# FFN weight loads alternate between two DMA queues in a fused transformer layer on 8 cores

**Profile.** One profiled execution on the slowest core, in us unless ns is written; L12 is line 12 of the kernel. 1 busy time (PEld: TensorE's weight loads), 2 busy tenths in 40 slices (PEclk: granted clock), 3 DMA queues, 4 the chain that ended last, 5 costly groups with the idle time before them and its releaser, 6 DMA issues.

```text
span 267.2 us, 3327 instructions; the slowest of 8 cores (264.3 to 267.2 us)
## 1 busy us (share of the span) xinstructions
PE 227.8 (85%) x1280; PEld 134.4 (50%) x1280; DVE 121.2 (45%) x223; ACT 88.2 (33%) x174; POOL 32.0 (12%) x57
## 2 busy tenths in 40 slices
PE   3277999979999999899998994994899999977664
PEld 0055776657855488476784652441333334444332
DVE  0535676647660975546946979804800001100002
ACT  5423233313741076819518545441200001000000
POOL 6004000000425303000201101100000000000000
PEclk9998999999999999999999999998599999999979
DMA  7999999999999999999999999999999999999981
GB/s 176 304 334 337 322 339 343 325 320 330 312 294 317 331 326 343 323 344 344 319 305 284 315 339 319 345 341 338 345 337 350 344 314 320 347 340 351 348 279 42
DMA packets 18512, 84.73 MB, mean 317 GB/s; under 512 B 2443, under 2 KB 3116, under 8 KB 12608
## 3 DMA queue, kind: packets, MB, share of 16 engines
q1 hardware_dynamic: 12552, 65.42, 74.8%
q0 software_dynamic: 5120, 18.17, 20.1%
q10 hardware_dynamic: 824, 0.92, 1.2%
HBM read 83.64 MB, written 0.33 MB: 314 GB/s over the span
## 4 chain that ended last, share of the span: by engine, by line
PE 61%; DMA 26%; DVE 8%; ACT 2%; issue 2%; SPq 1%; DVEq 0%
PE ps L1029 21%; PE ps L1294 13%; DMA main<-dn_dram 12%; DMA main<-ada_e_dram 9%; DMA xs<-xT_dram 4%; PE ps L1040 3%; PE ps L1171 3%; PE ps L1050 3%; PE ps L1224 3%; PE ps L1101 2%; PE ps L990 2%; PE ps L1128 1%; PE ps L1139 1%; DVE acc_l L744 1%; DVE L L888 1%
## 5 line engine op out<-in xcount | busy, mean ns | idle before, releaser
L1029 PE MATMUL ps<-whi,hhi 128*128 128x512 f32 x96 | 40.0, 417 | 1.2 <-ACT VB L581 1.2
L1029 PE MATMUL ps<-whi,hlo 128*128 128x512 f32 x96 | 37.6, 392 | 0.0
L1029 PE MATMUL ps<-wlo,hhi 128*128 128x512 f32 x96 | 37.5, 391 | 0.0
L744 DVE SCALAR_TENSOR_TENSOR acc_l<-ring_a,silc,acc_l 128x1024 f32<-128x1024 f32 x24 | 30.7, 1280 | 7.9 <-DMA ring_a<-ada_l_dram 7.4
L479 ACT ACTIVATE whi<-wraw 128x512 fp32r<-128x512 f32 (+1 forms) x20 | 14.2, 712 | 36.6 <-PE ps L1029 22.6
L1029 PEld LDWEIGHTS ps<-whi,hhi 128*128 128x128 f32 x96 | 18.2, 189 | 11.9 <-issue 6.1
L422 POOL DMA_DIRECT2D ring_a<-ada_l_dram x28 | 15.2, 548 | 72.5 <-DVE acc_l L744 47.9
L726 DVE TENSOR_TENSOR wlo<-wraw,whi 128x512 fp32r<-128x512 f32 (+1 forms) x20 | 15.8, 792 | 10.9 <-ACT whi L479 10.9
L1029 PEld LDWEIGHTS ps<-whi,hlo 128*128 128x128 f32 x96 | 18.0, 188 | 4.1
L1029 PEld LDWEIGHTS ps<-wlo,hhi 128*128 128x128 f32 x96 | 18.1, 189 | 3.2
L968 DVE TENSOR_TENSOR actn<-ps,sil 128x512 f32<-128x512 f32 (+1 forms) x3 | 1.9, 647 | 38.6 <-ACT sil L672 38.6
(11 more groups left out here) (185 smaller groups left out, 367.1 us busy)
## 6 DMA issues: line engine op xcount, KB each, us to landing
ring_a<-ada_l_dram POOLq DMA_DIRECT2D x28, 512.0 KB, 11.7
main<-ada_e_dram SPq DMA_DIRECT2D x8, 1024.0 KB, 23.0
main<-wq_dram SPq DMA_DIRECT2D x4, 1024.0 KB, 23.6
main<-w_dram SPq DMA_DIRECT2D x4, 1024.0 KB, 21.5
main<-wo_dram SPq DMA_DIRECT2D x4, 1024.0 KB, 15.1
ringz<-gu_dram SPq DMA_DIRECT2D x4, 1024.0 KB, 16.4
main<-gu_dram SPq DMA_DIRECT2D x4, 1024.0 KB, 23.2
main<-dn_dram SPq DMA_DIRECT2D x4, 1024.0 KB, 33.1
```

Of the source, the lines that this page charges most:

```text
L744: ins = STT(acc_l[:, :], w_, s_, acc_l[:, :], ALU.mult, ALU.add)
L1029: mm = MM(bank[:, :], H[h][:, kk, P * t:P * t + P], split(p, w)[:, c0:c0 + 512], start=(kk == 0 and i == 0), stop=(kk == KD - 1 and i == 2))
```

**Starting point.**

- time, median of 3: 271.12 us (270.76 to 271.72)
- the profiled execution: 269.13 us, span of its slowest core 267.2 us
- busy: TensorE, VectorE, ScalarE, GpSimd: 227.8, 121.2, 88.2, 32.0 us
- moved by DMA: 84.73 MB, mean 317 GB/s
- 145 to 155 us: DMA share 0.97, 297 GB/s
- 165 to 195 us: DMA share 0.97 to 1.01, 340 to 344 GB/s
- 240 to 250 us: DMA share 0.99, 342 GB/s, TensorE busy 6.94 of 10 us
- TensorE waits for w_down's items: 8.2 us in all (rings m, n, main)

**Task.**

```python
mod = silu(c) @ w_ada + b_ada
sh_m, sc_m, gt_m, sh_f, sc_f, gt_f = split(mod, 6)
h = rmsnorm(x, g_mix) * (1 + sc_m) + sh_m
proj = h @ w_in                        # q, k, v of two kinds of attention, gates
mix = concat([moba_attention(...), nsa_attention(...)])
x = x + gt_m * (mix @ w_out)
h = rmsnorm(x, g_ffn) * (1 + sc_f) + sh_f
gate, up = split(h @ w_gu, 2)
x = x + gt_f * ((silu(gate) * up) @ w_down)
```

**Change tried.** The sync engine issues FFN items 0, 2, 4, ... 34; GpSimd issues 1, 3, 5, ... 33, between and behind its last late items. Odd items in the w slots count on semaphores of their own. Each of the first items now waits for its space itself. Sizes, slots, sources and TensorE's work stay.

```diff
+        s_mp = [sem(f"main{i}_by_gpsimd") for i in (1, 3)]
...
             if kind == "w":
-                return s_m[i], 16 * (5 + n)
+
+                return (s_mp[i // 2], 16 * n) if i % 2 else (s_m[i], 16 * (5 + n))
...
+        def ffn(queue, f):
+
+            kind, i = order_f[f % NS]
+            if f >= NS:
+                queue.wait_ge(s_fu, f - NS + 1)
+            elif kind == "w":
+                queue.wait_ge(s_used, I_O + 1 + i)
+            elif kind == "a":
+                queue.wait_ge(s_lc, 30 + 2 * i)
+            elif kind in "zcmn":
+
+
+                queue.wait_ge(*dict(z=(s_pw, N_KV), c=(s_kc, 1), m=(s_pvA, 1), n=(s_pvB, 1))[kind])
+            if f < N_F - 1:
+                queue.dma_start(f_slot(f)[:, 0:f_width(f)], f_src(f)).then_inc(f_sem(f)[0], 16)
+            else:
+                for i, s_ in enumerate((f_sem(f)[0], s_last)):
+                    queue.dma_start(f_slot(f)[:, D * i:D * i + D], f_src(f)[:, D * i:D * i + D]).then_inc(s_, 16)
...
-            for f in range(N_F):
-                ffn(f)
+            for f in range(0, N_F, 2):
+                ffn(sp, f)
             result(sp, 0)
...
-            for h in range(14, 32):
+            for h in range(14, 25):
                 late(h)
+
+            ffn(pool, 1)
+            ffn(pool, 3)
+            late(25)
+            ffn(pool, 5)
+            late(26)
+            late(27)
+            ffn(pool, 7)
+            for h in range(28, 32):
+                late(h)
+            for f in range(9, N_F, 2):
+                ffn(pool, f)
```

**Predicted.** From the attention on, bytes moved by the DMA engines were taken as the bound: last byte at 259.3 us, plus 3.5 us of matmuls, plus the output, a change of 0. Forecast 271.3 us, between 268.5 and 275.0 us.

**After the run.** Slower: a run takes 3.8% more time than it did.

The changed kernel takes 281.43 us (median of 4, 280.29 to 282.50), beside 271.12 us of the kernel before on the same chip (median of 3, 270.76 to 271.72): ratio 1.0375, 95% interval 1.0331 to 1.0418. The profiled execution took 280.81 us, and its slowest core, now core 7, has a span of 278.9 us.

What follows compares the result with a forecast made beforehand.

Steps and rivals of the forecast that it cites:

- A byte costs the same engine time on either queue: DMA engines: a megabyte takes 1.14% of engine time on one queue, 1.11% on the other; the change takes away no byte.
- The engines are never short of issued work, so the last byte lands where it did: End of the FFN transfers: both queues feed the same 16 engines, last byte still at 259.3 us, a change of 0.
- Late item 26 lands at about 166 to 168 us, a stall of 0 to 2 us: Attention: item 26 waits behind odd FFN items, 4.2 MB with itself from 141.4 us; VectorE likely stalls 0 to 2 us.
- A stall would be absorbed: 8.2 us of TensorE's waits for w_down, and over 20 us of transfers in hand when the first slot comes free: Attention to FFN: TensorE's 8.2 us wait for w_down and over 20 us of transfers in hand would hide the stall.
- The last two items may land in another order, a microsecond either way: End of the FFN: the last two items might swap their landing order, worth a microsecond faster or slower.
- It ends slower if GpSimd's queue gets clearly less than half of the engines, then about 275 us: Both queues full: late items 26 and 27 some 10 us late, beyond 8 us of slack; slower had chance 0.35.

**Why the prediction was wrong.**

The prediction was 271.3 us, no measurable change; it measured 281.43 us, 3.75% slower, against a range that ended at 275.0 us.

**Main cause.** FFN items 1 and 3 were issued on GpSimd's queue ahead of late adaLN item 25, and item 5 ahead of 26 and 27, which VectorE adds in program order between the steps of the softmax. Late item 26, issued at 148.4 us, was added at 177.1 us instead of 167.4 us on core 1; the attention ended 10 us late, the space for the next FFN items that it frees came 10 us late, and by then both queues had run dry: DMA share 0.47 from 180 to 190 us, where it had been 0.99. With only items 1, 3, 5 and 7 on GpSimd's queue the kernel took 275.44 us beside 268.9 us (ratio 1.0265). With all 17 odd items there, but late items 25 to 27 issued earlier between them, it took 273.26 us (1.0161). With no item moved and two needless VectorE operations of 5.48 us in the attention it took 275.43 us (one execution), with the same share of 0.47. So the stall makes 6 to 7 of the 10 us.

**Second cause.** With the early items back on the sync engine and the rest still alternating, the kernel took 271.91 us: 1.24% was left. w_down's odd items landed behind even ones that are used after them, so TensorE waited for item 31 while 32 to 34 arrived, and then had four items' matmuls to do, 8.4 us on core 0, behind the last landing it waited for; the kernel before had at most two, 3.3 to 3.5 us. With w_down's items in one queue as well the kernel took 269.02 us, ratio 1.0006. The whole change with only w_down's items in one queue took 274.66 us, ratio 1.0234.

**What stays open.** In the profiled execution of the whole change only core 0 ended with four items' matmuls behind the last wait. The other seven, the slowest among them, ended with two, 3.27 us, no more than the kernel before. The slowest core had lost some 4 us elsewhere: its DMA share was 0.55 from 140 to 150 us, where it had been 0.95, as its first FFN item could go out only at 146.53 us instead of 141.94 us. Nothing that the change moved had been issued before that, and the granted clock had been 0.90 to 0.94 in three of the four stretches of 20 us from 60 to 140 us, where it had been 1.00. How much of the 3.75% belongs to this is not measured.

Step by step:

- *A byte costs the same engine time on either queue.* Right: 1.10% and 1.07% of the span a megabyte after the change. The alternation of items 9 to 23 by itself costs nothing (ratio 1.0006).
- *The engines are never short of issued work, so the last byte lands where it did.* Wrong, and this step sank the prediction. They were never short before only because the next three items, whose space the attention's end frees, were issued at 178.3 us, with some work left in the queues. That work was small: an attention that ended 10.2 us late left the engines idle for 5.3 us, so by estimate about 5 us of transfers were in hand. I read a full DMA row as a property of the kernel; it depended on the attention's end. After the change the kernel ran out of items it was allowed to issue.
- *Late item 26 lands at about 166 to 168 us, a stall of 0 to 2 us.* Right in kind, wrong in size: VectorE got to it 9.7 us late. The working has a slip as well, since 4.2 MB at half of 297 GB/s end at about 170 us and not 168, but the main error is what was counted: 4.2 MB ahead of and with it, from an empty queue. GpSimd's queue moved 5.85 MB from 142.6 to 177.1 us on core 1. Late items 23 and 24, issued at 135.9 and 139.0 us, were the main part left out: two of 512 KB, up to 1.05 MB. The rate that I assumed held: 5.85 MB in 34.5 us is 170 GB/s, half of the total.
- *A stall would be absorbed: 8.2 us of TensorE's waits for w_down, and over 20 us of transfers in hand when the first slot comes free.* Wrong. The 20 us were counted behind the attention's end, and the stall acts ahead of it, where the 7 items that wait for space from the attention and the output projection can't be issued yet. And TensorE's waits for data are no slack against a delay of the data itself: the dry time of the DMA engines passes through to the end. The bare stall cost 6.5 us.
- *The last two items may land in another order, a microsecond either way.* Right in kind, too small and with no sign: with the early items back on the sync engine it was not the last two only, and the odd ones were late; 1.24%, about 3.3 us.
- *It ends slower if GpSimd's queue gets clearly less than half of the engines, then about 275 us.* The outcome named came (late items some 10 us late, the attention behind them), but not by that condition, since the queue had its half. That 275 us is also what the stall alone measured is luck: the price was put on a slower queue, and the full change cost 6 us more.

**What to carry to other kernels.**

A DMA row that is full in every slice doesn't say that a delay elsewhere is free: look at what the queues still hold when the next batch may be issued, and by which event. Before putting a large prefetch on a queue, list what that queue brings for a consumer that works in program order, and count all that is already in it; a few small loads behind 3 MB of prefetch can hold a whole stage. And where items are used in strict order and awaited one by one, two queues can deliver them in pairs or out of order, as here; keep the last ones in one queue.

**What the runs showed of the hardware.**

While both queues are full, they share the 16 engines here by packets, not by bytes. In the kernel before, from 174 to 182 us on core 1, where the sync engine's rows are 8 KB and the late items' are 4 KB (packets, MB, share of 16 engines in that stretch):

```profile
q1 hardware_dynamic: 250, 1.81, 65.4%
q0 software_dynamic: 245, 0.92, 35.1%
```

Equal packets, and half the bytes for the queue with the short rows. The Trainium skill's page "DMA: Bandwidth & Descriptors", under "Queues, rings and completion order", says that each engine takes turns between the queues that have work, a packet at a time; this trace agrees, with 250 and 245 packets as the profile counts them. After the change both queues hold 8 KB rows for a while, and the bytes are about even (1.17 MB and 1.24 MB from 154 to 162 us on core 1). So where the late items met the sync queue's 8 KB rows in this trace, they got a third of the bytes.

From 174 to 182 us after the change GpSimd's queue is nearly alone, and it fills the engines without the other: 2.66 MB, 99.9%. It isn't slow in itself.

```profile
q0 software_dynamic: 585, 2.66, 99.9%
q1 hardware_dynamic: 13, 0.03, 1.0%
```

The mean granted clock of the cores was 0.90 to 0.95 in the four executions after the change, and 0.967 to 0.986 in the profiled one before. On core 1 it was 0.67 from 170 to 180 us, between its two levels of 1.2 and 2.4 GHz, while TensorE stood waiting for the softmax, and 0.82 to 0.90 from 200 to 250 us, where it had been 1.00. The kernel with the same stall and w_down in one queue had 0.954 to 0.975.

The clock was lower well ahead of the change, too. From 60 to 100 us it was 0.89 to 0.95 on all eight cores of the profiled execution after the change, in stretches of 20 us in which TensorE was busy throughout on the slowest core; in the kernel before and in all six kernels of the experiments it was 1.00 there. Up to its first FFN item the changed kernel issues the same work as the kernel before. On core 7 the 288 matmuls of the key and value projection took 118.1 us in all, beside 115.9 us on the same core before, so slower matmuls account for some 2 us of the 4.6 us by which that core's first FFN item went out late. Why the clock was lower, there and through the FFN, stays open, and so does what it cost: the whole change was not run again beside the kernels of the experiments.
